# A second buffer for the modulation tiles of a two-layer diffusion backbone

### Which function is being tuned?

```python
def half_ffn(x, j, s):
    h = modulate(rmsnorm(x, g[2 * s]), mod[:, 3 * s], mod[:, 3 * s + 1])
    y = swiglu(h, p['ffn_w1'][l, j], p['ffn_w3'][l, j], p['ffn_w2'][l, j])
    return x + 0.5 * mod[:, 3 * s + 2][:, None] * rmsnorm(y, g[2 * s + 1])

x = half_ffn(x, 0, 0)
h = modulate(rmsnorm(x, g[2]), mod[:, 3], mod[:, 4])
y, new = token_mixing(h, p, l, ctx)
x = x + mod[:, 5][:, None] * rmsnorm(y, g[3])
x = half_ffn(x, 1, 2)
```

### Which lines change?

The modulation tiles get two buffers, each with a semaphore of its own, and are loaded in pairs. The second buffer lies over the tail of the mixing constants and the start of the parameters, where the cached keys and values now stand. Those keys and values are loaded once per layer beside the mixing constants, after all tiles of the first network are used. The output of the modulation product that nobody reads moves from the constants to the arena, and `mrow` moves to the start of the arena.

```diff
-for _name, _w in (("bmod", 9 * KT), ..., ("rnw", HD), ("kc", 2 * P), ("vc", GW)):
+for _name, _w in (("kc", 2 * P), ("vc", GW), ("bmod", 9 * KT), ..., ("rnw", HD)):
...
+KV_W = 2 * P + GW
...
+        tile_b = nc.alloc_sbuf_tensor_at("tile_b", [P, DM], FP, offset=const_at + -(-4 * (MIX_AT + 2 * DM) // 32) * 32)[:, :]
...
-        mtile = area(2 * GF_T * NTOK, DM)
-        mrow = area(2 * GF_T * NTOK + DM, 256)
+        mtile = [area(2 * GF_T * NTOK, DM), tile_b]
+        mrow = area(0, 256)
-        unread = const[:, MIX_AT + 2 * DM:MIX_AT + 2 * DM + DM // 2].bitcast(mybir.dt.bfloat16)
+        unread = area(2 * GF_T * NTOK + DM, DM // 2).bitcast(mybir.dt.bfloat16)
...
-                        sp.dma_start(par[:, :], I["par"][l]).then_inc(sig.par_loaded, 16)
+                        sp.dma_start(par[:, KV_W:PARAM_W], I["par"][l][:, KV_W:PARAM_W]).then_inc(sig.par_loaded, 16)
...
-                    def tile(lm, m, t, i=0):
-                        sp.wait_ge(tile_used, i * 4 + (t + 1))
-                        sp.dma_start(mtile, I["w_cols"][lm, i * 4 + m]).then_inc(tile_loaded, 16)
+                    def tile_pair(lm, m, t, i=0):
+                        for u in range(2):
+                            sp.wait_ge(tile_used, i * 4 + (t + u + 1))
+                            sp.dma_start(mtile[u], I["w_cols"][lm, i * 4 + (m + u)]).then_inc(tile_loaded[u], 16)
...
                             if count:
-                                tile(lm, m, t)
+                                tile_pair(lm, m, t)
...
                                     if count:
-                                        for b in (2 * u + 1, 2 * u + 2):
-                                            tile(lm, m + b, t + b, i)
-                            at = 2 * (GF_T - 3) + 1
+                                        tile_pair(lm, m + 2 * u + 2, t + 2 * u + 2, i)
+                            at = 2 * (GF_T - 2)
...
                             for u in range(KT):
                                 load(n + u, GF_T * P, I["w2"][l, d0 + u])
-                                for b in range(at, min(at + 2, count)):
-                                    tile(lm, m + b, t + b)
-                                at += 2
+                                if at < count:
+                                    tile_pair(lm, m + at, t + at)
+                                    at += 2
                         if s == 0:
-                            sp.wait_ge(tile_used, TILES_BEFORE[l, 2, 0] + 1)
+                            sp.wait_ge(tile_used, TILES_BEFORE[l, 2, 0] + 2)
                             sp.dma_start(const[:, MIX_AT:CONST_W], I["const"][:, MIX_AT:CONST_W])\
                                 .then_inc(mix_loaded, 16)
+                            sp.dma_start(par[:, 0:KV_W], I["par"][l][:, 0:KV_W]).then_inc(mix_loaded, 16)
...
-                        dve.sem_inc(tile_used, 1)
+                        dve.sem_inc(tile_used, 2)
...
                     def mod_pair(m, t, i=0):
-                        dve.drain()
                         for u in range(2):
-                            dve.wait_ge(tile_loaded, i * 64 + 16 * (t + u + 1))
+                            dve.drain()
+                            dve.wait_ge(tile_loaded[u], i * 32 + 16 * (t // 2 + 1))
...
-                                last = V.scalar_tensor_tensor(unread, mtile, 1.0, condb[:, c * DM:(c + 1) * DM],
+                                last = V.scalar_tensor_tensor(unread, mtile[u], 1.0, condb[:, c * DM:(c + 1) * DM],
```

More of the change, by code:

```diff
@@ L126 @@
 _at = 0
-for _name, _w in (("bmod", 9 * KT), ("normw", 6 * KT), ("ba", 4), ("gb", 1), ("m0", 1), ("rd", 12),
-                  ("gnw", HD), ("rnw", HD), ("kc", 2 * P), ("vc", GW)):
+for _name, _w in (("kc", 2 * P), ("vc", GW), ("bmod", 9 * KT), ("normw", 6 * KT), ("ba", 4), ("gb", 1), ("m0", 1),
+                  ("rd", 12), ("gnw", HD), ("rnw", HD)):
     PARAMS[_name] = (_at, _w)
@@ L207, in build @@
         raw = sb("raw", SLOTS * SLOT_W)
+        const_at = -(-nc.sbuf_base // 32) * 32
         const = sb("const", CONST_W)
         par = sb("par", PARAM_W)
+        tile_b = nc.alloc_sbuf_tensor_at("tile_b", [P, DM], FP, offset=const_at + -(-4 * (MIX_AT + 2 * DM) // 32) * 32)[:, :]
         modS = sb("modS", 9 * KT * 2)[:, :].rearrange("p (m c) -> p m c", c=2)
@@ L312, in build @@
         first_loaded = [once(f"first{i}_loaded") for i in range(SLOTS)]
-        cond_ready, y_out = once("cond_ready"), once("y_out")
+        y_out = once("y_out")
         u_done = once("u_done")
@@ L331, in build @@
         split_begun = once("split_begun")
-        tile_loaded = once("tile_loaded")
+        tile_loaded = [once(f"tile{i}_loaded") for i in range(2)]
         tile_used = once("tile_used")
         condb_loaded = once("condb_loaded")
-        condb_ready = once("condb_ready")
+        cond_ready = once("cond_ready")
         mix_loaded = once("mix_loaded")
@@ L457, in _ @@
                                 sp.wait_ge(na_oc, PAIRS(l, NT * 2))
-                                sp.dma_start(par[:, :], I["par"][lm]).then_inc(signals[lm].par_loaded, 16)
+                                sp.dma_start(par[:, KV_W:PARAM_W], I["par"][lm][:, KV_W:PARAM_W])\
+                                    .then_inc(signals[lm].par_loaded, 16)
                                 sp.dma_start(condb, I["condb"]).then_inc(condb_loaded, 16)
@@ L1035, in ffn @@
                             act.wait_ge(condb_loaded, 16 * (l + s // 2 + 1))
-                            fn(condb, condb, ACT.Silu).then_inc(condb_ready, 1)
+                            fn(condb, condb, ACT.Silu).then_inc(cond_ready, 1)
                         if s:
@@ L1219, in _ @@
                             act.wait_ge(sig.lg_ready, 2)
-                            act.wait_ge(mix_loaded, 16 * (l + 1))
+                            act.wait_ge(mix_loaded, 32 * (l + 1))
                             for zz in range(2):
@@ L1450, in ffn @@
                                 lm = l if s == 0 else l + 1
-                                dve.wait_ge(condb_ready, lm + 1)
+                                dve.wait_ge(cond_ready, lm + 2)
                                 dve.wait_ge(signals[lm].par_loaded, 16)
@@ L1659, in _ @@
                     dve.wait_ge(sig.unit_done, UD(U_GATES))
-                    dve.wait_ge(mix_loaded, 16 * (l + 1))
+                    dve.wait_ge(mix_loaded, 32 * (l + 1))
                     b0 = half(U_GATES)
```

### Where does the old version spend its time?

One profiled execution on the slowest core, in us unless ns is written; L12 is line 12 of the kernel. 1 busy time (PEld: TensorE's weight loads), 2 busy tenths in 40 slices (PEclk: granted clock), 3 DMA queues, 4 the chain that ended last, 5 costly groups with the idle time before them and its releaser, 6 DMA issues.

```text
span 3125.2 us, 48646 instructions
## 1 busy us (share of the span) xinstructions
PE 2872.0 (92%) x19812; PEld 2768.6 (89%) x19812; DVE 1372.8 (44%) x1998; ACT 577.0 (18%) x972; POOL 1530.3 (49%) x1556
## 2 busy tenths in 40 slices
PE   6999999798888799999989999989988897999996
PEld 3999999698888699999979999978887886999996
DVE  4663562724556566311166526534446455110212
ACT  2110011312213521001131000122222144100111
POOL 2766765433323366555547567544233133555553
PEclk8999999899899899999989999999998998999998
DMA  7343333211102224321223423322111120212211
GB/s 276 114 142 127 121 133 113 81 58 45 46 28 95 80 88 145 117 81 60 83 66 135 135 100 136 139 90 91 47 45 45 48 89 27 81 60 85 78 60 62
DMA packets 55586, 285.25 MB, mean 91 GB/s; under 512 B 6112, under 2 KB 11872, under 8 KB 37024
## 3 DMA queue, kind: packets, MB, share of 16 engines
q1 hardware_dynamic: 48240, 262.84, 24.3%
q10 hardware_dynamic: 7216, 20.60, 1.8%
HBM read 273.45 MB, written 9.97 MB: 91 GB/s over the span
## 4 chain that ended last, share of the span: by engine, by line
PE 61%; DVE 19%; DMA 9%; issue 6%; ACT 3%; DVEq 1%; POOL 0%; SPq 0%; ACTq 0%
PE ps L559 18%; PE ps L560 17%; PE ps L561 17%; DVE const L1352 9%; DMA arena<-in_w_cols 9%; DVE hidden L1431 2%; PE ps L762 2%; DVE arena L1416 1%; PE ps L725 1%; PE ps L705 1%; DVE rstd L1428 1%; ACT arena L977 1%; DVE xT L1419 1%; ACT hidden L977 1%; PE ps L745 1%
## 5 line engine op out<-in xcount | busy, mean ns | idle before, releaser
L512 POOL TENSOR_SCALAR wsplit<-raw 128x512 fp32r<-128x512 f32 (+2 forms) x776 | 490.3, 659 | 1554.9 <-issue 810.2
L559 PE MATMUL ps<-h,wsplit 128*128 128x320 f32 (+1 forms) x3488 | 1095.5, 314 | 40.8 <-DVE h L1399 30.3
L560 PE MATMUL ps<-h,wsplit 128*128 128x320 f32 (+1 forms) x3488 | 1086.3, 311 | 0.0
L561 PE MATMUL ps<-h,wsplit 128*128 128x320 f32 (+1 forms) x3488 | 1085.8, 311 | 0.0
L517 POOL TENSOR_TENSOR wsplit<-raw,wsplit 128x512 fp32r<-128x512 f32 (+2 forms) x776 | 1046.8, 1380 | 0.0
L559 PEld LDWEIGHTS ps<-h,wsplit 128*128 128x128 f32 (+1 forms) x3488 | 662.0, 190 | 53.7 <-issue 27.4
L560 PEld LDWEIGHTS ps<-h,wsplit 128*128 128x128 f32 (+1 forms) x3488 | 662.1, 190 | 0.0
L561 PEld LDWEIGHTS ps<-h,wsplit 128*128 128x128 f32 (+1 forms) x3488 | 661.5, 190 | 0.0
L1352 DVE SCALAR_TENSOR_TENSOR const<-arena,const 128x1024 bf16<-128x1024 f32 x240 | 386.6, 1611 | 260.0 <-DMA arena<-in_w_cols 246.0
L559 PE MATMUL ps<-hidden,wsplit 128*128 128x320 f32 x1408 | 442.8, 314 | 29.2 <-DVE hidden L1431 24.4
L560 PE MATMUL ps<-hidden,wsplit 128*128 128x320 f32 x1408 | 441.3, 313 | 0.0
(11 more groups left out here) (174 smaller groups left out, 2472.9 us busy)
## 6 DMA issues: line engine op xcount, KB each, us to landing
raw<-in_w SPq DMA_DIRECT2D x88, 1024.0 KB, 5.1
arena<-in_w_cols SPq DMA_DIRECT2D x120, 512.0 KB, 3.6
raw<-in_w SPq DMA_DIRECT2D x64, 704.0 KB, 4.2
raw<-in_w_in SPq DMA_DIRECT2D x30, 1024.0 KB, 4.8
first_raw<-in_w_mod SPq DMA_DIRECT2D x12, 1024.0 KB, 5.1
raw<-in_w_out SPq DMA_DIRECT2D x8, 768.0 KB, 4.3
spill<-xT ACTq DMA_DIRECT2D x2, 2560.0 KB, 8.9
xT<-spill ACTq DMA_DIRECT2D x2, 2560.0 KB, 10.2
```

Of the source, the lines that this page charges most:

```text
L512: nc.gpsimd.tensor_scalar(w[:, 0, at], src[:, at], 1.0, 1.0, ALU.mult, ALU.mult)\
L559: mm(out, w[0], x[0], start=first, stop=False)
L560: mm(out, w[0], x[1], start=False, stop=False)
L561: return mm(out, w[1], x[0], start=False, stop=last)
```

### What were the times without the change?

| | |
|---|---|
| time, median of 3 runs | 3125.93 us |
| the profiled execution's own time | 3126.94 us |
| its span in the profile | 3125.2 us |
| mean granted clock of TensorE | 0.957 |
| TensorE matmul busy | 2872.0 us (92%) |
| VectorE busy | 1372.8 us (44%) |
| GpSimd busy | 1530.3 us (49%) |
| ScalarE busy | 577.0 us (18%) |
| chain that ended last | PE 61%, DVE 19%, DMA 9%, issue 6% |
| of it, DVE const L1352 (modulation) | 9% |
| of it, DMA arena<-in_w_cols (its tiles) | 9% |

### Did it help?

| | before | after |
|---|---|---|
| time, median | 3126.12 us | 3083.86 us |
| lowest to highest of 4 | 3125.15 to 3128.53 | 3082.82 to 3084.24 |
| the profiled execution's own time | 3126.94 us | 3083.82 us |
| its span | 3125.2 us | 3082.0 us |
| TensorE matmul busy | 2872.0 us | 2858.8 us |

A forecast was written before the change was run, and what follows sets the result against it. TensorE was taken to bound the feed-forward groups, with VectorE slower where there are tiles. Five waits at 7.4 us, 37 us, plus 4.8 us for copies made 42 us less: 3084 us expected, between 3077 and 3103.

The forecast's parts named there:

- VectorE's lag is the cause: Feed-forward groups with tiles: VectorE falls about 0.7 us behind per unit; TensorE waits five times at first w2 unit, 24.4 us.
- VectorE's unit falls to 10.9 us: Modulation in groups with tiles: 14.8 us less 3.9 idle, or about 12.7 with slower second-tile products; both under TensorE's 14.06.
- Each wait costs 7.4 us: TensorE at first w2 unit: 7.4 us lost per wait in the 180 us stretch, 4.7 idle, at clock 0.98 against 1.00.
- The sum: TensorE's whole expected gain: five waits at 7.4 us, 37 us, plus 4.8 us for late w2 copies, 42 us.
- The strongest way to no gain: SyncE's queue: paired tile loads delay weight loads; TensorE waits 0.8 us in some 55 units, 44 us, time 3128; same 0.04.
- The separate load of keys and values costs nothing: Added load of keys and values: stands long before the mixing and should cost nothing.

### Why was the prediction right?

The kernel was forecast at 3084 us and takes 3083.86 us. The main cause of the gain: with one buffer the second tile of each pair could not be loaded before VectorE had used the first, which held VectorE 3.9 us in a unit and made the unit 14.8 us long against TensorE's 14.06 us. The lag came due where TensorE needed the group's last hidden row. With the second buffer those waits of TensorE, 24.4 us in five, and two for late copies of w2 results, 4.8 us, are gone, and with them the stretches at a low clock that followed. Two kernels that differ only in the second buffer, both with the new placement and the old order of loads, show it: 3128.08 us with one buffer and 3084.78 us with two, beside 3127.82 us for the kernel before.

- *VectorE's lag is the cause, and TensorE feels it only at the end of a group.* Right. With one buffer and the old placement kept, but the modulation products cut to a quarter of their columns, the kernel took 3081.15 us although VectorE still waited 3.87 us for each second tile.
- *VectorE's unit falls to 10.9 us (14.8 less the wait of 3.9), or 12.7 us if the second tile's products become as slow as the first's.* Without its wait for TensorE's side the unit measured 12.3 us. Three of its four products now take about 2.1 us instead of two; the third went from 1.23 to 2.14 us, as it now begins beside the subtracts of GpSimd's splits. The subtract that ends the unit also takes longer, 1.87 us against 1.32 us. 12.3 us is under 14.06 us, so VectorE keeps up, but the margin is about half of what the plain subtraction gives.
- *Each wait costs 7.4 us, 4.7 us idle and the rest in clock.* Right: three extra VectorE products in the last unit of each of the five groups, and nothing else, brought back 24.4 us of waits and cost 33.0 us by the medians, somewhat less than five times 7.4 us; in one window 2.7 us went with the lower clock on top of 4.2 us idle. With one extra product the waits were 1.2 us at most, 5.7 us in all, and cost 6.6 us: the clock part belongs to the long waits.
- *The sum, five waits at 7.4 us and 4.8 us for the two late copies, 42 us.* It came out at 42.3 us, and so close partly by luck, as two small terms were off in opposite directions. In equal windows TensorE got 236 matmuls further over the five stretches that had a long wait, 34.6 us at 0.1465 us each. That is about 37 us less three new waits for GpSimd's splits, 2.0 us in all, which the sum did not have; they are absent with the short products, and what brings them is not shown. The longer of the two waits for a w2 copy, 3.3 us, also cost clock, which the sum left out: around it, from 1800 to 1860 us, the kernel before had 43 matmuls less than the kernel after, 6.3 us.
- *The strongest way to no gain: tile loads that wait for VectorE hold back the weight loads behind them in SyncE's queue.* It did not happen with two buffers, where TensorE waits 9.8 us for splits in all, against 7.8 us before. The mechanism is real, though: paired loads with one buffer made those waits 34.4 us and the kernel 3134.54 us, slower than before.
- *The separate load of keys and values costs nothing.* Right: with that load and the new placement, but one buffer and the old order of loads, the kernel took 3128.08 us beside 3127.82 us before the change.

### What carries over to other kernels?

When a helper engine's unit of work is a little longer than the main engine's, the main engine looks fully busy until the first point where it needs the helper's last result; sum the lag over the units and look for the bill there. Compare the two periods first: once the helper is under the main engine's period, a wait inside it is free; here a second buffer and less work per unit bought the same. Price a wait of the main engine by how much work it gets done in an equal window, not by its idle time alone.

### What did the runs show of the hardware?

**The clock.** After a wait of 4.7 us in the kernel before, and after one of 4.9 us in the kernel with three extra products, TensorE's granted clock was at half, the 1.2 GHz level, and some us later back at the full level, 2.4 GHz. A window of the kernel before, inside the stretch from 85 to 265 us:

```profile
231.00:236.00 5.00, 5.00 (x20) 5.00 (x20) 2.46 (x4) 0.00 (x0) 0.00 (x0) 0.50 0.45 156
```

Two of the kernel with three extra products, whose wait ended at 231.6 us:

```profile
232.00:236.00 4.00, 4.00 (x16) 4.00 (x16) 3.76 (x7) 0.00 (x0) 0.00 (x0) 0.50 0.24 44
240.00:244.00 4.00, 4.00 (x29) 4.00 (x28) 3.74 (x6) 0.00 (x0) 4.00 (x5) 1.00 0.38 156
```

Both of the last show TensorE busy all the time, with 16 against 29 matmuls. The waits of at most 1.2 us in the kernel with one extra product left the clock at 1.00 in the stretch from 85 to 265 us. A figure between the two levels, as 0.98 over 180 us, is a mean over the stretch. The Trainium skill, "TensorE: Matmul & The Clock Gate", Part 1, says that idle time drops the engine to half its clock and sustained work releases it, with only these two states; the trace agrees, 0.50 and 1.00.

**VectorE beside GpSimd.** In one unit of after, the same product of 1024 columns took 2.08, 2.16 and 2.14 us where it began while GpSimd ran its four subtracts (98.25 to 105.87 us), and 1.23 us where it began after them, with GpSimd idle. The Trainium skill, "SBUF — State Buffer", section "Who interferes with whom", says that a VectorE instruction with two SBUF inputs contends with a GpSimd instruction that reads SBUF. The trace agrees: 1.7 times the time. Who pays depends on the pair of operations: in the kernel before, where the third product ran beside GpSimd's other operation of a split, it took 1.23 us, but four of those operations took 4.39 us, against 2.37 us in after. The slower third product is part of why two buffers saved less of VectorE's unit than the wait that they removed. Over the whole kernel the products' busy time rose from 386.6 to 437.3 us, most of the rise of VectorE's busy time from 1372.8 to 1431.4 us.
